# Expert weights in a ring of nine 2 MB places: gate and up matrices by one 4 MB transfer where their two places are neighbours

## The edit

Gate and up halves on neighbouring places as one transfer.

The four slots and `reg_v` now lie in one piece of memory, with the nine places in the order of their use. Where the two halves of a gate or up matrix fall on two neighbouring places among the first eight and are not among the first nine halves, they come by one transfer of 4 MB with one semaphore. SyncE issues it when both places are free, which is when the old half 1 would have been issued; the order of all loads stays. TensorE waits for the whole 4 MB before it reads either half. Down matrices, and an up matrix that falls on places 8 and 0 (every third expert), stay in halves of 2 MB.

```diff
--- before.py
+++ after.py
@@ -111,12 +111,17 @@
                 pass
             return sb(name, shape), rounded
 
-        ring, ring_r = zip(*[sb_twice(f"ring{s}", [P, UNIT]) for s in range(SLOTS)])
+        RING_ORDER = (3, 2, 0, 1)
+        with ExitStack() as rounded_first:
+            rounded = [rounded_first.enter_context(nc.sbuf_tensor(f"ring{s}_r", [P, UNIT], f32r)) for s in RING_ORDER]
+        ring_all = sb("ring_all", [P, SLOTS * UNIT + 4608])
+        ring_r = [rounded[RING_ORDER.index(s)] for s in range(SLOTS)]
+        ring = [ring_all[:, RING_ORDER.index(s) * UNIT:(RING_ORDER.index(s) + 1) * UNIT] for s in range(SLOTS)]
 
         reg_x, reg_x_r = sb_twice("reg_x", [P, 4096])
         reg_t, reg_t_r = sb_twice("reg_t", [P, 4096])
         reg_q, reg_q_r = sb_twice("reg_q", [P, 4096])
-        reg_v, reg_v_r = sb_twice("reg_v", [P, 4608])
+        reg_v = ring_all[:, SLOTS * UNIT:]
         work = sb("work", [P, 4, EXT])
         ident = sb("ident", [P, P])
         before = sb("before", [P, P])
@@ -187,8 +192,7 @@
 
         ye_hi = reg_q_r[:, 2048:2560]
         ye_lo = reg_q_r[:, 2560:3072]
-        half_ring = [ring[slot][:, h * UNIT // 2:(h + 1) * UNIT // 2] for slot in (3, 2, 0, 1) for h in range(2)]
-        half_ring.append(reg_v[:, 0:4096])
+        half_ring = [ring_all[:, h * UNIT // 2:(h + 1) * UNIT // 2] for h in range(HALVES)]
         spare = [half_ring[(EXPERTS * EXPERT_HALVES + j) % HALVES] for j in range(2)]
         ln2_b_all, squares = spare[0][:, 0:D], spare[0][:, D:2 * D]
         out_all = spare[1].rearrange("p (t d) -> p t d", t=TILES)
@@ -414,9 +418,18 @@
         def half_place(e, j):
             return (e * EXPERT_HALVES + j) % HALVES
 
-        def half_count(e, j):
-
-            return ((e * EXPERT_HALVES + j) // HALVES + 1) * 16
+        def loaded_whole(e, m):
+
+            return m < 2 and e * EXPERT_HALVES + 2 * m >= HALVES and half_place(e, 2 * m) < HALVES - 1
+
+        landings, landed_at = [0] * HALVES, {}
+        for e_ in range(EXPERTS):
+            for j_ in range(EXPERT_HALVES):
+                whole = loaded_whole(e_, j_ // 2)
+                place_ = half_place(e_, j_ - j_ % 2 if whole else j_)
+                if not whole or j_ % 2 == 0:
+                    landings[place_] += 16
+                landed_at[e_, j_] = half_landed[place_], landings[place_]
 
         def half_view(e, j, n):
             return half_ring[half_place(e, j)].rearrange("p (c n) -> p c n", n=n)
@@ -527,8 +540,12 @@
                     sp.dma_start(x_sb, x_v).then_inc(x_again, 16)
 
             def expert_half(e, j):
-                sp.dma_start(half_ring[half_place(e, j)], half_src[j][expert(e)]
-                             ).then_inc(half_landed[half_place(e, j)], 16)
+                place = half_place(e, j)
+                if not loaded_whole(e, j // 2):
+                    sp.dma_start(half_ring[place], half_src[j][expert(e)]).then_inc(half_landed[place], 16)
+                elif j % 2 == 1:
+                    both = ring_all[:, (place - 1) * UNIT // 2:(place + 1) * UNIT // 2]
+                    sp.dma_start(both, (gate_v, up_v)[j // 2][expert(e)]).then_inc(half_landed[place - 1], 16)
 
             half_read = (gate_begun, gate_filled, up_begun, up_filled, y_begun, y_filled)
             ends = None
@@ -549,9 +566,14 @@
                                     sp.dma_start(ln2_rows[q * BLOCK:(q + 1) * BLOCK, which, :],
                                                  row[:, q * QD:(q + 1) * QD].broadcast_to([BLOCK, QD])).then_inc(ln2_landed, 16)
                             sp.wait_ge(blocks_ready, 1)
+                        ends_before = ends
                         if before_j == 0:
                             ends = sp.value_load(blocks[0:1, EXPERTS + before_e + 1:EXPERTS + before_e + 2], min_val=1, max_val=64)
-                        sp.wait_ge(half_read[before_j], ends)
+                        whole = loaded_whole(e, j // 2)
+                        if whole and j % 2 == 1:
+                            sp.wait_ge(half_read[(before_j - 1) % EXPERT_HALVES], ends if before_j else ends_before)
+                        if not whole or j % 2 == 1:
+                            sp.wait_ge(half_read[before_j], ends)
                     expert_half(e, j)
 
 
@@ -1633,7 +1655,7 @@
 
             def gate_or_up(e, m, begun, filled):
                 for h, read in ((0, begun), (1, filled)):
-                    pe.wait_ge(half_landed[half_place(e, 2 * m + h)], half_count(e, 2 * m + h))
+                    pe.wait_ge(*landed_at[e, 2 * m + h])
                     w = half_view(e, 2 * m + h, FE)
                     for c in range(2):
                         for q in range(QUARTERS):
@@ -1644,7 +1666,7 @@
 
             def down_product(e):
                 for h, read in ((0, y_begun), (1, y_filled)):
-                    pe.wait_ge(half_landed[half_place(e, 4 + h)], half_count(e, 4 + h))
+                    pe.wait_ge(*landed_at[e, 4 + h])
                     wd = half_view(e, 4 + h, D)
                     for c in range(2):
                         for j in range(4):
```

## The computation

```python
SEQ, D_MODEL = 256, 2048
N_GROUPS, EXPERTS_PER_GROUP, D_EXPERT = 4, 8, 512

def hier_moe(x, w_group, b_group, w_router, b_router, w_gate, w_up, w_down):
    ...
    g_top_p, g_idx = lax.top_k(g_probs, 1)
    ...
    e_top_l, e_idx = lax.top_k(e_sel, 2)
    ...
    for gi in range(N_GROUPS):
        h = (jax.nn.silu(jnp.einsum('td,edf->tef', xt, w_gate[gi]))
             * jnp.einsum('td,edf->tef', xt, w_up[gi]))
        y = y + jnp.einsum('tef,efd->td', h * gate[:, gi, :, None], w_down[gi])
```

## Baseline

| what | value |
|---|---|
| time before, median of 3 | 1313.13 us (1310.98 to 1315.4) |
| time of the profiled execution | 1312.98 us |
| its span | 1311.3 us |
| PE (TensorE matmul) busy | 1092.1 us, 83% |
| PEld (TensorE weight load) busy | 600.2 us, 46% |
| DVE (VectorE) busy | 581.1 us, 44% |
| ACT (ScalarE) busy | 311.8 us, 24% |
| chain that ended last | DMA 48%, PE 48% |
| DMA over the whole span | 471.43 MB, mean 360 GB/s |

### One profiled run, no edit

One profiled execution on the slowest core, in us unless ns is written; L12 is line 12 of the kernel. 1 busy time (PEld: TensorE's weight loads), 2 busy tenths in 40 slices (PEclk: granted clock), 3 DMA queues, 4 the chain that ended last, 5 costly groups with the idle time before them and its releaser, 6 DMA issues.

```text
span 1311.3 us, 21523 instructions
## 1 busy us (share of the span) xinstructions
PE 1092.1 (83%) x8236; PEld 600.2 (46%) x8236; DVE 581.1 (44%) x820; ACT 311.8 (24%) x529; POOL 168.0 (13%) x391
## 2 busy tenths in 40 slices
PE   9999999999989776679877976797677776768986
PEld 8998889778844222223322432242222322223442
DVE  6544555665365243224433543252233424224565
ACT  5433476884151000001100100110000000001122
POOL 3000023331021010001100111010000101000110
PEclk9999999999989799888987999898888879888998
DMA  9755554547789999999999999999999999998796
GB/s 348 213 190 193 178 167 164 195 144 268 314 358 427 428 427 428 427 429 427 427 427 428 427 427 428 428 426 430 425 428 428 427 428 427 428 426 360 318 426 286
DMA packets 64299, 471.43 MB, mean 360 GB/s; under 512 B 9445, under 2 KB 9541, under 8 KB 39265
## 3 DMA queue, kind: packets, MB, share of 16 engines
q1 hardware_dynamic: 62432, 464.42, 86.4%
q0 software_dynamic: 1232, 4.31, 0.9%
q10 hardware_dynamic: 560, 1.59, 0.4%
HBM read 467.78 MB, written 2.41 MB: 359 GB/s over the span
## 4 chain that ended last, share of the span: by engine, by line
DMA 48%; PE 48%; ACT 2%; DVE 2%; issue 1%; ACTq 0%; POOL 0%; DVEq 0%; POOLq 0%
DMA ring<-in_w_up 29%; DMA ring<-in_w_gate 18%; PE ps L1640 10%; PE ps L1343 8%; PE ps L1345 7%; PE ps L1344 7%; PE ps L1651 4%; PE ps L1600 2%; PE ps L1630 2%; PE ps L1623 1%; PE ps L1388 1%; PE ps L1396 1%; PE ps L1606 1%; PE ps L1414 1%; PE ps L1506 0%
## 5 line engine op out<-in xcount | busy, mean ns | idle before, releaser
L1640 PE MATMUL ps<-ring,reg_q 128*32 128x512 f32 x2144 | 320.5, 734 | 176.5 <-DMA ring<-in_w_up 88.2
L1640 PEld LDWEIGHTS ps<-ring,reg_q 128*32 128x32 f32 x2144 | 76.8, 122 | 400.6 <-issue 241.0
L1212 DVE COPY reg_q<-ps 128x512 f32<-128x512 f32 x36 | 38.0, 1055 | 470.8 <-PE ps L1640 470.8
L978 DVE TENSOR_TENSOR ring_r<-ring,ring_r 128x2048 fp32r<-128x2048 f32 x50 | 114.8, 2309 | 40.8 <-ACT ring_r L764 40.5
L1343 PE MATMUL ps<-reg_t_r,ring_r 128*128 128x256 f32 x416 | 120.7, 290 | 0.8 <-DVE ring_r L1050 0.6
L1344 PE MATMUL ps<-reg_x_r,ring_r 128*128 128x256 f32 x416 | 117.5, 283 | 0.0
L1345 PE MATMUL ps<-reg_t_r,ring_r 128*128 128x256 f32 x416 | 117.5, 283 | 0.0
L1651 PE MATMUL ps<-ring,work 128*32 128x512 f32 x1008 | 115.8, 595 | 1.1
L764 ACT CAST ring_r<-ring 128x2048 fp32r<-128x2048 f32 x50 | 94.2, 1902 | 28.3 <-DMA ring<-in_w_in 28.3
L682 POOL COPY pick_gate<-work 128x2 f32 x36 | 6.7, 187 | 695.4 <-PE ps L1686 693.8
L906 ACT COPY reg_q<-ps 128x512 f32<-128x512 f32 x36 | 37.7, 1048 | 215.6 <-PE ps L1640 215.6
(11 more groups left out here) (272 smaller groups left out, 1409.9 us busy)
## 6 DMA issues: line engine op xcount, KB each, us to landing
ring<-in_w_gate SPq DMA_DIRECT2D x64, 2048.0 KB, 37.3
ring<-in_w_down SPq DMA_DIRECT2D x54, 2048.0 KB, 40.5
ring<-in_w_up SPq DMA_DIRECT2D x53, 2048.0 KB, 40.3
ring<-in_w_in SPq DMA_DIRECT2D x35, 1024.0 KB, 5.2
reg_v<-in_w_up SPq DMA_DIRECT2D x11, 2048.0 KB, 40.2
reg_v<-in_w_down SPq DMA_DIRECT2D x10, 2048.0 KB, 41.9
ring<-in_w_out SPq DMA_DIRECT2D x16, 1024.0 KB, 5.1
reg_v<-ext_dram POOLq DMA_DIRECT2D x8, 512.0 KB, 6.2
```

The source lines that it names most:

```text
L978: v.tensor_tensor(lo_part(i), raw_part(i), hi_part(i).bitcast(f32), ALU.subtract).then_inc(part_split, 1)
L1212: v.tensor_copy(gu_turned[:, 1], ps[:, 1, :].rearrange("p (m c) -> p m c", c=FC)).then_inc(up_sb, 1)
L1640: ins = p.matmul(ps[q * BLOCK:(q + 1) * BLOCK, m, :], xeT[:, 2 * h + c, q * BLOCK:(q + 1) * BLOCK], w[:, c * 4 + q, :], start=h == 0 and c ...
```

## Expected

The prediction took the DMA engines, busy at 427 GB/s from 410 us on, as the bound. Costs of 7.6 us (4.9, 1.7, 1) less 1.6 us of rate gave +6.0 us: 1319 us, range 1313.5 to 1322.5.

## On the chip

Change in run time: +0.47%.

The changed kernel takes 1320.85 us (median of 5, 1316.83 to 1321.29) against 1315.21 us for the kernel before (median of 5, 1310.98 to 1315.89, its three runs and two more beside the changed one): ratio 1.0047, 95% interval 1.0033 to 1.0060. It is slower, by about 5.6 us between the medians, 0.47% by the ratio. (The ratio is worked out over all the executions and is not exactly that of the two medians.) The profiled execution of the changed kernel is the fastest of its five, 1316.83 us with a span of 1315.1 us, so its trace shows 3.8 us of the difference.

The account below looks back on a forecast made before the run.

Parts of the forecast that it names:

- the gain in rate: On the DMA queue, fewer transfers lift the rate from 427 towards 434 GB/s: 3.9 us at most, 1.6 us taken.
- the small gaps: In the DMA queue, later frees of two-block experts and of the first experts may leave gaps: 1 us together.
- The main cause: At three-block expert 28, up 0 of expert 29 waits for up 1's event; DMA runs dry one half earlier: 4.9 us.
- The whole landing: Near the end, expert 30's up lands whole, so up 0's matmuls come behind the landing too: about 1.7 us more.
- The strongest way to end not slower: Joined transfers close the whole rate gap; last down halves set the end, without the 1.7 us: about 1315 us.

## Review

### Why the prediction was right, and where it missed

The prediction was 1319 us, 6.0 us slower; measured were 1320.85 us and 5.6 us slower (1.0047, 1.0033 to 1.0060). The direction, the place and the main mechanism held. Beside it the clock was left out, and the gain in rate and the small gaps were mis-sized. These nearly cancel, so that the sum comes so close is in part luck.

**The main cause, held and shown.** The kernel is slower because the joined transfer of expert 29's up matrix leaves the DMA queue one 2 MB half short ahead of a stall, so that all that is loaded behind it lands 4.9 us later. The prediction said that the DMA queue runs dry only once, in expert 28, which has three blocks of rows. Before the change three halves of expert 29 are issued ahead of that stall (gate 0, gate 1, up 0). Joined, up 0 has to wait for the place of up 1, which comes free only when the last block of expert 28 has read its first gate half. So one 2 MB half, 4.9 us at 427 GB/s, is missing from the stock of loads issued ahead, and the queue restarts no earlier for it. In the trace after, nothing is issued from 1170.25 to 1215.80 us, and DMA moves nothing from 1204 to 1212 us, where it was empty from 1212 to 1220 us before. From the end of the batch behind expert 28's up matrix to the landing of expert 30's the four profiled kernels in which the first half of expert 29's up matrix goes out ahead of the stall took 66.3 to 66.4 us, and the three in which it waits for the second half's place took 71.3 to 71.4 us. With nothing joined but the halves issued at the joined moment the kernel took 1320.9 us, 1.0065 of the kernel before (1.0051 to 1.0079), and the up matrix of expert 30 landed 5.12 us later than in the same kernel without the late issue (0.2 us of that had come up by expert 28). With expert 29's up matrix alone joined, it took 1.0052 (1.0039 to 1.0065); with the other 49 joined and this one in halves, 0.9993 (0.9984 to 1.0003). One transfer of fifty carries the whole loss. The new place in memory is no part of it: with all loads as before it took 1.0007 (0.9996 to 1.0017).

**The term left out: TensorE's clock.** The prediction reckoned only with the landing. But TensorE, which had waited 0.83 us for expert 30's up matrix before, waits 6.08 us for it after the change, and the granted clock falls from 1.00 (2.4 GHz) to 0.51 in the stretch 1256 to 1260 us, which is the level of 1.2 GHz. The 32 matmuls behind the landing take 5.78 us instead of 3.64 us, 2.1 us more, on the path to the end. In two kernels that had the longer stall without a whole landing of expert 30's up (the halves issued late, and expert 29's up matrix alone joined), two waits of 2.6 and 2.9 us with 1.92 us of matmuls between them did the same: 3.61 and 3.62 us for 16 matmuls instead of 1.92 us. In the changed kernel with expert 29's up in halves the wait was 2.40 us and the clock stayed at 1.00. The Trainium skill, TensorE: Matmul & The Clock Gate, section "HAM oscillation — how this bites in real kernels", describes the same: when the waits for DMA between batches of matmuls grow long, the next batch starts at half rate. This trace agrees: 0.51 after 6.08 us without work. So the stall is worth its 4.9 us and 1.7 to 2.1 us more.

**The whole landing, 1.7 us: right in the trace, not seen in the time.** The prediction added 1.7 us because the matmuls of expert 30's up half 0 now come behind the landing too. The trace has it: 32 matmuls instead of 16 stand behind the landing, 3.64 us against 1.92 us at full clock. But putting expert 30's up in halves beside expert 29's gave 1.0000 (0.9989 to 1.0011) against 0.9993 (0.9984 to 1.0003) with expert 29's alone: no gain. In the profile of the former two other batches ran at the low clock (3.61 instead of 1.92 us, 5.11 instead of 3.64 us). The term can't be called shown in the time.

**The gain in rate, taken at 1.6 us: too small by the trace.** Expert 28's up matrix landed at 1185.3, 1186.4 and 1186.2 us in the three kernels with 4 MB transfers, and at 1188.3, 1187.7, 1187.9 and 1189.1 us in the four without them ahead of it: 2.3 us earlier on the mean, over 45 joined loads, about 0.05 us for each. The prediction had reckoned with 49 saved transfers for the whole kernel; there are 50. It had read its 1.6% from a stretch of 6 us at 434 GB/s, called one without interruption. At that rate 6 us hold 2.6 MB, more than one half, so a transfer ended in it too, and the same stretch showed 429 GB/s in the kernel with the same loads and only the new place in memory. So that reading supports no price of a transfer's end; the long stretches show 427 GB/s before and 429 GB/s after (410 to 600 us). Whether the gain in rate belongs to the fewer transfer ends or to packets of 32 KB instead of 16 KB is not settled. In the time it didn't show either: all but one joined transfer kept gives 0.9993, with an interval that holds 1.

**The small gaps, put at 1 us: less, as far as the traces show.** The late issue leaves small gaps behind two-block experts: from 600 to 640 us the changed kernel moved 16.96 MB, the kernel before 17.11 MB, 0.35 us less. But up to expert 28 the late issue alone brought its up matrix only 0.2 us later (1187.87 against 1187.65 us, one trace each). The landings above already contain these gaps.

**Why the sum came out.** Forecast: 4.9 + 1.7 + 1.0 - 1.6 = 6.0 us. Read from the traces: 4.9 us for the stall, 1.7 us for the whole landing, about 2.1 us for the clock, less about 2.3 us of rate with the gaps in it: about 6.4 us, against 5.6 us measured between the medians. The clock's 2.1 us, absent from the forecast, stands against 0.7 us more of rate and 1.0 us less of gaps. The profiled pair shows only 3.8 us, because the kernel before had one batch at the low clock (3.37 us instead of 1.92 us) where the changed one had not, and because its own landing gain was 3.0 us.

**The strongest way to end not slower**, joined transfers that close the gap in rate and a path that leaves out the whole landing, would have given about 1315 us. It did not come: the gain in rate by the mean of the traces was 2.3 us instead of 3.9 us, and the fallen clock, which that case did not have, stood against it.

### What to carry to other kernels

A ring of buffers is a stock against a stall, and joining two loads makes the stock coarser: the first part is then issued only when the place of the last is free. In a kernel that is bound by DMA, look for the few moments in which the queue is empty, count what has been issued ahead of each, and leave those loads in small pieces. Joining the other 49 neither cost nor gained anything here that the time shows (0.9993, 0.9984 to 1.0003). After each such stall, look at how long TensorE waits for the first late landing, as a wait there can cost the clock on top.

### What the runs showed of the hardware that was not expected

Two transfers of 64 partitions each, with 32 KB rows, were far slower here than one of 128 partitions with the same bytes: with 49 loads cut like this the stretches from 410 us on moved 214 to 261 GB/s where 427 GB/s were moved, and the kernel took 2034.7 us instead of 1314.9 us. The Trainium skill, SBUF — State Buffer, section "Door 1: The DMA port swizzle (why `[64,N]` ≈ `[32,N]`)", says that partitions 0 to 63 reach only half of the 16 ports, with about 218 GB/s. That agrees in direction with this trace. About 206 of the 403 MB came in such transfers; if these alone ran at 218 GB/s and the rest at 427, the mean would be about 287 GB/s, an estimate from that page's figure, and 214 to 261 were measured. So something more slows the mixture, and the runs do not show what.

The clock of TensorE scatters in the batches behind a wait. The kernel before and the one that differs from it only in the place in memory load the same halves in the same order, and yet the 16 matmuls behind expert 28's up took 3.37 us in the one and 1.92 us in the other, and the first 32 matmuls of expert 31 took 3.64 and 5.26 us. The same 16 matmuls at expert 28 took 1.92 us in four of the seven profiled kernels that moved at full rate, and 3.37, 3.46 and 3.61 us in the other three. Each was profiled once. Differences of 1.5 us between two single traces mean little until such batches are compared.
